# Part of a gated merge computed between the items of the attention outputs, sigmoid by exp and ln

**Profile.** How to read it: one execution, slowest core, us unless ns; L and a number is a source line. 1 busy time by engine, 2 the same in 40 slices (tenths; PEclk the granted TensorE clock), 3 DMA queues, 4 the chain that set the end, 5 groups by cost and what they waited for, 6 DMA issues and landing times.

```text
span 1482.3 us, 21097 instructions; the slowest of 8 cores (1470.1 to 1482.3 us)
## 1 busy us (share of the span) xinstructions
PE 1138.0 (77%) x7648; PEld 629.7 (42%) x7648; DVE 967.5 (65%) x1421; ACT 668.2 (45%) x1148; POOL 126.2 (9%) x175
## 2 busy tenths in 40 slices
PE   0335899178776769999889589639876788999995
PEld 0115754144443544444334475314443563444442
DVE  5979799935445687886658577966444662235456
ACT  2357662436565653333137464445556552222242
POOL 2910000300000020000000000000000000000000
PEclk9756899589996559999999799959988558999998
DMA  9995639981203002367946929611033000259114
GB/s 168 192 140 146 146 78 158 151 128 26 36 15 51 27 16 37 65 93 150 202 88 137 245 57 141 56 35 41 14 43 47 26 12 10 34 102 216 23 58 170
DMA packets 172181, 132.69 MB, mean 90 GB/s; under 512 B 52720, under 2 KB 145456, under 8 KB 171056
## 3 DMA queue, kind: packets, MB, share of 16 engines
q1 hardware_dynamic: 85520, 90.35, 25.6%
q0 software_dynamic: 86560, 41.00, 23.4%
HBM read 132.76 MB, written 39.55 MB: 116 GB/s over the span
## 4 chain that ended last, share of the span: by engine, by line
PE 54%; DVE 24%; ACT 11%; issue 6%; DMA 4%; SPq 0%; DVEq 0%; ACTq 0%
PE ps L1787 13%; PE ps L1851 7%; PE ps L1789 6%; PE ps L1392 4%; PE ps L1385 4%; PE ps L1101 4%; DVE T L1191 3%; DVE T L1193 3%; PE ps L1332 2%; DMA tb_bt<-stg 2%; PE ps L1049 2%; ACT hT L790 2%; DVE T L1192 1%; DVE E L1199 1%; DVE E L1222 1%
## 5 line engine op out<-in xcount | busy, mean ns | idle before, releaser
L1787 PE MATMUL ps<-hT,wbf 128*128 128x512 bf16 x1024 | 246.3, 384 | 15.0 <-DVE tAb L1821 7.9
L1805 ACT ACTIVATE sg<-ps 128x512 f32<-128x512 f32 x128 | 76.4, 597 | 252.1 <-PE ps L1789 248.7
L1787 PEld LDWEIGHTS ps<-hT,wbf 128*128 128x128 bf16 x1024 | 99.3, 99 | 137.1 <-issue 25.6
L1851 PE MATMUL ps<-mg,wbf 128*128 128x512 bf16 x512 | 115.2, 387 | 4.7 <-DVE mg L1822 4.7
L1255 PE MATMUL ps<-hT,wbf 128*128 128x512 bf16 x512 | 111.9, 379 | 0.0
L502 POOL DMA_DIRECT2D wbf<-w_in x42 | 37.1, 885 | 750.5 <-PE ps L1789 323.9
L1817 DVE TENSOR_TENSOR mg<-sg,ps 128x512 bf16<-128x512 f32 x64 | 43.9, 686 | 80.7 <-ACT sg L1805 79.6
L1821 DVE TENSOR_TENSOR tAb<-sg,ps 128x512 f32<-128x512 f32 x64 | 44.0, 687 | 63.5 <-ACT sg L1805 62.6
L1851 PEld LDWEIGHTS ps<-mg,wbf 128*128 128x128 bf16 x512 | 50.8, 99 | 68.1 <-issue 10.0
L1891 DVE SCALAR_TENSOR_TENSOR xo<-ps,gate_l,xo 128x512 f32<-128x512 f32 x64 | 46.8, 747 | 50.0 <-PE ps L1851 49.8
L1101 PE MATMUL ps<-wbf,hT 128*128 128x256 bf16 x512 | 64.3, 289 | 16.9 <-ACT hT L1906 9.8
(11 more groups left out here) (257 smaller groups left out, 2175.5 us busy)
## 6 DMA issues: line engine op xcount, KB each, us to landing
wbf<-w_in POOLq DMA_DIRECT2D x32, 512.0 KB, 9.1
wbf<-w_mod POOLq DMA_DIRECT2D x24, 512.0 KB, 22.5
xt<-x SPq DMA_DIRECT2D x4, 2048.0 KB, 44.9
tb_bt<-stg SPq DMA_DIRECT2D x32, 256.0 KB, 3.2
Bt<-tb_bt SPq DMA_DIRECT2D x8, 1024.0 KB, 9.5
GT<-tb_gt SPq DMA_DIRECT2D x16, 512.0 KB, 6.5
xo<-x SPq DMA_DIRECT2D x4, 2048.0 KB, 25.5
xs_scr<-xo SPq DMA_DIRECT2D x4, 2048.0 KB, 10.3
```

What stands on the lines that cost most here:

```text
L1787: pe.i.matmul(b1[:], wm[:, kt, oc2 * 128:(oc2 + 1) * 128], hTs(kt, tt * 512, 512), start=(kt == 0), stop=(kt == 7))
L1805: s_ma.inc(act.i.activation(SG[q % 2][:], PS[(q % 2) * 2][:], AF.Sigmoid), l, part, b, oc2, tt)
L1851: mm = pe.i.matmul(PS[q % 6][:], wv[oc // 2][:, kt, (oc % 2) * 128:(oc % 2 + 1) * 128], mg[:, kt * T + tt * 512: kt * T + (tt + 1) * 512], ...
```

**Timings so far.**

- time, median of 2 runs: 1483.09 us (1481.16 to 1485.03)
- profiled execution: 1483.31 us, span of its slowest core 1482.3 us
- busy share of the span: PE 77%, DVE 65%, ACT 45%, POOL 9%
- mean granted clock, all cores: 0.849 to 0.854
- layer 0: outputs, merge: from 468.7 to 556.5 us, then to 750.7 us
- layer 1: outputs, merge: from 1151.4 to 1230.8 us, then to about 1397 us
- one item, start to start: 5.49 us with c = 0; 3.44 us with c = 1 in layer 1
- chain that ended last: PE 54%, DVE 24%, ACT 11%

**Reference program.**

```python
h = rmsnorm(x, p['norm_g']) * (1.0 + scale) + shift
proj = h @ p['w_in']              # ... q, k, v, gates, m_a, m_b
y_a = y_a * jax.nn.silu(gate_a)   # branch A
...
o = rmsnorm(o, ...)               # branch B: attention outputs, head by head
y_b = y_b * jax.nn.silu(gate_b)
merged = jax.nn.sigmoid(m_a) * (y_a @ p['w_pa']) + jax.nn.sigmoid(m_b) * (y_b @ p['w_pb'])
x = x + gate * (merged @ p['w_o'])
```

**Change tried.** 24 of the 32 tiles of part 0 move into the attention outputs of both layers, 3 to every 2 items. There they use PSUM banks 2 and 3 alone, so the scores of an item use banks 0 and 1 instead of four banks in turn. Their sigmoid is exp(-ln(1 + exp(-x))) in three ScalarE operations in place, in one buffer. The order of part 0 and of its weight blocks is changed to fit, buffers of the tables are moved and partly folded together, and the 40 tiles left in the merge take the table work in denser steps.

```diff
+    MERGE = [(0, b, oc2, tt) for b, oc2 in ((3, 0), (3, 1), (2, 1), (0, 0), (0, 1), (1, 0), (2, 0), (1, 1)) for tt in range(NTT)]
+    MERGE += [(1, b, oc2, tt) for b in range(4) for oc2 in range(2) for tt in range(NTT)]
+    NQO = 24
+    OUTQ = [[([c * 12 + i * 3 // 2], [c * 12 + i * 3 // 2 + 1] if i % 2 else []) for i in range(8)] for c in range(2)]
...
         def scores(i):
...
-                b = (i * 2 + half) % 4
-                if i >= 2:
-                    pe.wait_ge(s_pm, l, c, i - 2, half)
+                if i >= 1:
+                    pe.wait_ge(s_pm, l, c, i - 1, half)
...
+        def part0(q):
+            part, b, oc2, tt = MERGE[q]
+            wp, wm = pe_w("p0", l, b), pe_w("m0", l, b)
+            if q == 0:
+                pe.wait_ge(s_lgv, l, 1, 1, 3, "KE")
+            else:
+                pe.wait_ge(s_ma, l, q - 1, "e")
+            for kt in range(8):
+                pe.i.matmul(PS[2][:], wm[:, kt, oc2 * 128:(oc2 + 1) * 128], hTs(kt, tt * 512, 512), start=(kt == 0), stop=(kt == 7)) if kt < 7 else s_mm.inc(
+                    pe.i.matmul(PS[2][:], wm[:, kt, oc2 * 128:(oc2 + 1) * 128], hTs(kt, tt * 512, 512), start=False, stop=True), l, q, "m")
+            if q >= 1:
+                pe.wait_ge(s_mv, l, *MERGE[q - 1])
+            for kt in range(4):
+                mm = pe.i.matmul(PS[3][:], wp[:, kt, oc2 * 128:(oc2 + 1) * 128], ya[:, kt * T + tt * 512: kt * T + (tt + 1) * 512], start=(kt == 0), stop=(kt == 3))
+            s_mm.inc(mm, l, part, b, oc2, tt)
...
         for i in range(NI):
             if c == 0:
                 pe_st(l, 1, 2 * i)
+            for q in OUTQ[c][i][0]:
+                part0(q)
             if i + 1 < NI:
                 scores(i + 1)
...
             sums(i)
+            for q in OUTQ[c][i][1]:
+                part0(q)
...
+        def sigmoid(q):
+            if q >= 1:
+                act.wait_ge(s_mv, l, *MERGE[q - 1])
+            s_ma.inc(act.on(act.i.activation(SGo[:], PS[2][:], AF.Exp, scale=-1.0), s_mm, l, q, "m"), l, q, "e")
+            s_ma.inc(act.on(act.i.activation(SGo[:], SGo[:], AF.Ln, bias=ones_f[:, 0:1], scale=1.0), s_ma, l, q, "e"), l, q, "l")
+            s_ma.inc(act.on(act.i.activation(SGo[:], SGo[:], AF.Exp, scale=-1.0), s_ma, l, q, "l"), l, *MERGE[q])
...
+            for q in OUTQ[c][i][0]:
+                sigmoid(q)
             if i >= 1:
                 root(i - 1)
...
             s_oa.inc(act.i.activation(OSQ[i % 2][:], PS[4 + i % 2][:], AF.Square), l, c, *ITEMS[i], "sq")
+            for q in OUTQ[c][i][1]:
+                sigmoid(q)
...
+        def product(q):
+            part, b, oc2, tt = MERGE[q]
+            o = (b * 2 + oc2) * T + tt * 512
+            dve.wait_ge(s_mm, l, *MERGE[q])
+            s_mv.inc(dve.on(v.tensor_tensor(mg[:, o:o + 512], SGo[:], PS[3][:], ALU.mult), s_ma, l, *MERGE[q]), l, *MERGE[q])
+
         masks(0)
         for i in range(NI):
+            if c == 0:
+                dve_st(l, 1, 2 * i)
+            for q in OUTQ[c][i][0]:
+                product(q)
             if i + 1 < NI:
                 masks(i + 1)
-            if c == 0:
-                dve_st(l, 1, 2 * i)
             if i >= 1:
                 scaled(i - 1)
...
+            for q in OUTQ[c][i][1]:
+                product(q)
...
     def steps_at(q):
-        return (q + 1) * 3 // 4
-
-    AFTER = {3: [("K0",)]}
+        return (q + 1 - NQO) * STEP_N // STEP_D
+
+    AFTER = {NQO + 1: [("K0",)]}
...
     def pe_merge(l):
-        pe.wait_ge(s_ov, l, 1, 1, NTT - 1)
-        pe.wait_ge(s_oa, l, 1, 1, NTT - 1, "rt")
+        pe.wait_ge(s_pm, l, 1, NI - 1, 1)
         for q, (part, b, oc2, tt) in enumerate(MERGE):
+            if q < NQO:
+                continue
+            if q == 32:
+                pe.wait_ge(s_ov, l, 1, 1, NTT - 1)
```

More of the change, by code:

```diff
@@ L236, in __init__ @@
             assert r.top <= 210080
[L237 to L241, removed]
+            r = Region(152736)
+            self.ang = self.sc = b("ang", W, F32)
+            assert r.top <= 158080
+            r = Region(193696)
             self.q1, self.q2 = b("q1", 256, F32), b("q2", 256, F32)
-            assert r.top <= 151936
+            r = Region(193696)
+            self.tA = self.tB = b("tA", W, F32)
+            self.mag = b("mag", W // 2, F32)
+            assert r.top <= 201888
             r = Region(160928)
@@ L306, in build @@
     GL = r("GL", T, BF16)
-    nbg = r("nbg", 4, F32)
     VT = [r("VT%d" % c, NT * 256, BF16) for c in range(2)]
@@ L310, in build @@
     CS = [r("CS%d" % d, 512, F32) for d in range(2)]
+    nbg = r("nbg", 4, F32)
     TOT = [[r("TOT%d_%d" % (c, d), NT, F32) for d in range(2)] for c in range(2)]
@@ L326, in build @@
     OSQ = [r("osq%d" % i, 512, BF16) for i in range(2)]
-    ORL = r("orl", 512, F32)
+    SGo = r("sgo", 512, F32)
     ORS = [r("ors%d" % i, 512, F32) for i in range(2)]
@@ L446, in build @@
         for part, (wp, mcol) in enumerate(((w_pa_d, 2576), (w_pb_d, 3600))):
-            for b in range(4):
+            for b in ((3, 2, 0, 1) if part == 0 else range(4)):
                 wblk("p%d" % part, l, b, wp, 4, b * 256, 256)
@@ L485, in w_end @@
             return s_wom, (l, NTT - 1, i * 2 + 1)
-        return s_mm, (l, int(name[1]), i, 1, NTT - 1)
+        return s_mm, (l, int(name[1]), i, 0 if name in ("p0", "m0") and i == 2 else 1, NTT - 1)
     issued = [0]
@@ L708, in sp_xo @@
         if tt == 0:
-            sp.wait_ge(s_mm, l, 0, 3, 1, NTT - 1)
+            sp.wait_ge(s_mm, l, 0, 1, 1, NTT - 1)
         else:
@@ L1595, in scores @@
             for half in range(2):
-                b = (i * 2 + half) % 4
-                if i >= 2:
-                    pe.wait_ge(s_pm, l, c, i - 2, half)
+                if i >= 1:
+                    pe.wait_ge(s_pm, l, c, i - 1, half)
                 elif c == 0:
-                    pe.wait_ge(s_lgv, l, 1, 1, 2 + i, "KE")
+                    pe.wait_ge(s_lgv, l, 1, 1, 2, "KE")
                 else:
-                    pe.wait_ge(s_pm, l, 0, NI - 2 + i, half)
+                    pe.wait_ge(s_pm, l, 0, NI - 1, half)
                 for nl in range(2):
@@ L1606, in scores @@
                         col = (nl * 2 + d) * 128
-                        mm = pe.i.matmul(PS[b][:, col:col + 128], KE[c][d][h2 * 64:(h2 + 1) * 64, n * 128:(n + 1) * 128], QE[c][d][h2 * 64:(h2 + 1) * 64, n * 128:(n + 1) * 128], start=True, stop=True)
+                        mm = pe.i.matmul(PS[half][:, col:col + 128], KE[c][d][h2 * 64:(h2 + 1) * 64, n * 128:(n + 1) * 128], QE[c][d][h2 * 64:(h2 + 1) * 64, n * 128:(n + 1) * 128], start=True, stop=True)
                 s_scm.inc(mm, l, c, i, half)
@@ L1665, in root @@
         def root(i):
-            s_oa.inc(act.on(act.i.activation(ORL[:], PS[on_bank(c, i)][:], AF.Ln, bias=eps_t[:, 0:1], scale=1.0), s_onm, l, c, *ITEMS[i]), l, c, *ITEMS[i], "ln")
             if i >= 2:
@@ L1670, in root @@
                 act.wait_ge(s_ov, l, 0, *ITEMS[NI - 2 + i])
-            s_oa.inc(act.on(act.i.activation(ORS[i % 2][:], ORL[:], AF.Exp, scale=-0.5), s_oa, l, c, *ITEMS[i], "ln"), l, c, *ITEMS[i], "rt")
+            s_oa.inc(act.on(act.i.activation(ORS[i % 2][:], PS[on_bank(c, i)][:], AF.Ln, bias=eps_t[:, 0:1], scale=1.0), s_onm, l, c, *ITEMS[i]), l, c, *ITEMS[i], "ln")
+            s_oa.inc(act.on(act.i.activation(ORS[i % 2][:], ORS[i % 2][:], AF.Exp, scale=-0.5), s_oa, l, c, *ITEMS[i], "ln"), l, c, *ITEMS[i], "rt")
             act.wait_ge(s_oa, l, c, *ITEMS[i], "rt")
+        def sigmoid(q):
[4 more added lines that the diff above has]
+            s_ma.inc(act.on(act.i.activation(SGo[:], SGo[:], AF.Exp, scale=-1.0), s_ma, l, q, "l"), l, *MERGE[q])
         for i in range(NI):
@@ L1702, in masks @@
                     dve.wait_ge(s_om, l, 0, *ITEMS[NI - 2 + i])
-                s_pm.inc(dve.on(v.tensor_tensor(PM[(i * 2 + half) % 4][:], PS[(i * 2 + half) % 4][:], mask4[:], ALU.mult), s_scm, l, c, i, half), l, c, i, half)
+                s_pm.inc(dve.on(v.tensor_tensor(PM[(i * 2 + half) % 4][:], PS[half][:], mask4[:], ALU.mult), s_scm, l, c, i, half), l, c, i, half)
         def scaled(i):
@@ L1762, in dve_gla, with after_q @@
         dve_out(l, 1, tab)
-    MERGE = [(part, b, oc2, tt) for part in range(2) for b in range(4) for oc2 in range(2) for tt in range(NTT)]
+    STEP_N, STEP_D = 1, 1
+    def after_q(n, i):
+        return NQO + 3 * n + 5 + 2 * i
     def steps_at(q):
-        return (q + 1) * 3 // 4
-    AFTER = {3: [("K0",)]}
+        return (q + 1 - NQO) * STEP_N // STEP_D
+    AFTER = {NQO + 1: [("K0",)]}
     for n, (what, b) in enumerate([("B", b) for b in range(8)] + [("Z", b) for b in range(NG[1])]):
         for i in range(2):
-            AFTER.setdefault(4 * n + 7 + 2 * i, []).append((what, b, i))
+            AFTER.setdefault(after_q(n, i), []).append((what, b, i))
     def pe_merge(l):
-        pe.wait_ge(s_ov, l, 1, 1, NTT - 1)
-        pe.wait_ge(s_oa, l, 1, 1, NTT - 1, "rt")
+        pe.wait_ge(s_pm, l, 1, NI - 1, 1)
```

(6 more changed lines are left out.)

**Estimate beforehand.** Outputs were taken as a chain of waits, the merge as TensorE's with VectorE the floor in layer 0. Layer 1 -65 + 36 = -29, layer 0 -49 + 30 - 3 = -22, about -51 us: 1437 us, range 1395 to 1472.

**Effect.** The kernel now needs 1.1% more time.

The changed kernel took 1503.68 us (median of 11 runs) against 1489.29 us for the one before (10 runs); the ratio is 1.0112, 95% interval 1.0078 to 1.0146: the change made the kernel 1.1% slower. The forecast was 1437 us. Some runs in these medians are disturbed, with one die slower; the ratio and its interval leave them out.

A forecast was written before the change was run, and what follows sets the result against it.

The forecast's parts named there:

- In layer 0 VectorE sets the floor, some 145 us remain of 194, and about 49 go: Layer 0's merge: VectorE's 153 us less 24 products of 0.69 leaves 137, so the merge drops only about 49 us.
- 24 tiles of 2.59 us leave TensorE in layer 1, 65 us with the entry wait: Layer 1's merge: 24 x 2.59 = 62 us of TensorE plus about 3 us of entry waiting all go.
- The clock rises in the outputs: Attention outputs: granted clock rises from 0.50, since filled items would be about 80% busy; the item times presume it.
- The rival, a clock that stays low and 1540 us: Outputs: clock stays 0.50, an item costs about 11.3 us, each layer loses some 30; slower had chance 0.07.
- An item takes 7.5 us in the first half and 5.9 in the second: Outputs, with 1.5 tiles per item: about 7.5 us (+2.0) first half; TensorE-bound 5.9 second (+2.5 layer 1, +1.7 layer 0).
- The outputs grow by 36 us in layer 1 and 30 in layer 0, each less 3 for the entry: Attention outputs: longer items add 36 us in layer 1 and 30 in layer 0; about 3 us of merge-entry waiting goes.

**Why the prediction was wrong.**

The main cause of the outcome: in layer 0 the merge gave nothing back, because VectorE, and TensorE behind it, stood 35.9 us waiting for the residual x. Its loads are issued only after table pieces. The change moved the last of these from tile 45 to tile 58 of the merge and left the additions that need x at tiles 51, 56 and 60. With the additions alone moved behind the merge, that merge fell from 194.6 to 147.1 us and the kernel from 1503.7 to 1457.6, 2.1% faster than before the change. A second, smaller cause: between the items of the first half of the outputs, a tile cost almost what it saved in the merge.

Point by point:

- **In layer 0 VectorE sets the floor, some 145 us remain of 194, and about 49 go.** This is the step that failed: the merge took 194.6 us. It left out that the new tile numbers also decide when a queue may ask for x, and that VectorE works through its program in order: it stood 24.0 us before x, and TensorE 24.3 us before the product queued behind. The diff had the pieces' new schedule, and the kernel the untouched 51, 56 and 60. The amount of VectorE's work in the forecast, 137 us, was right (139.7 measured), but not the floor made from it. With the additions moved out, the merge took 147.1 us with 126.4 of VectorE's work in it, 20.7 more than the work, where the forecast allowed 8. That this looks like the forecast's 145 is luck. With the additions in place and x in time, about 159 us are to be expected (an estimate: 194.6 less 35.9); no run has just that.
- **24 tiles of 2.59 us leave TensorE in layer 1, 65 us with the entry wait.** Held: that merge went from 171.2 to 106.5 us, 64.7 against the 62 of the tiles, and the wait of 3.4 us at its entry is gone.
- **The clock rises in the outputs.** Held: the granted clock was 0.84 to 0.98 where it was 0.50. The rival, a clock that stays low and 1540 us, did not come (its own terms give a loss of 41 us in layer 0, not 30, and so about 1550). With tiles between the items of the second half alone, the items without tiles ran at 0.50 and the filled ones at 0.97. The Trainium skill, "TensorE: Matmul & The Clock Gate", part 1, says that the throttled state is the default and that activity releases it; by these numbers the traces agree. The same part gives 426.7 and 215.7 ns from start to start of a matmul of 512 columns at the two clocks; here 12 of them take 2.59 us, 216 ns each.
- **An item takes 7.5 us in the first half and 5.9 in the second.** The first was mis-sized. From the first tile to the thirteenth the first half took 71.2 us, 8.9 an item; the second was close, 12.2 us a pair, 6.1 an item. The forecast followed the waits through a pair but had no lower clock in it: TensorE waited 2.95 us for a state step that stood behind the norm's products on VectorE, and the 7 matmuls after that wait took 3.17 us instead of 1.67. With the state step ahead of the norm's products the first half took 62.8 us, near the 60 forecast. With only the first operation of the sigmoid left it took 64.5.
- **The outputs grow by 36 us in layer 1 and 30 in layer 0, each less 3 for the entry.** They grew by 44.4 and 40.8, so these two terms missed by 11 and 14 us. The first half explains 11 of either.
- The sum: against the forecast layer 0's merge missed by 49 us and the outputs by 25. The forecast had nothing for the stretch between layer 0's merge and layer 1's outputs, which was 7.1 us shorter on these cores, and layer 1's merge gave 2.7 more than its tiles. With both edits, the additions late and the state step first, the kernel took 1440.2 us against the forecast 1437. That is close, but it is another kernel, and the agreement rests in part on the additions having left the merge.

What stays open: between layer 0's merge and layer 1's outputs the mean over the cores was 396.9 us before and 393.1 after the change, with cores of one run up to 7 us apart. The 4.0 us more with the late additions may come from the three additions that VectorE then makes there; neither was taken apart.

The Trainium skill, "DMA: Bandwidth & Descriptors", in the part on the fixed cost of a DMA, says that a wait on a semaphore happens at the issuing sequencer, before dispatch. The trace agrees: the loads of x stand in SyncE's program behind the table's stores, were issued at 748.75 us, 2.6 us after the last store, and x came at 763.69.

**What to carry to other kernels.**

When work moves out of a loop whose iteration numbers also place other work, list everything that is pinned to those numbers, and for each transfer what must finish before it is issued. Then put each consumer of it behind that; one in-order engine that waits at a fixed place stops the work that had no need of the transfer. Work filled into a chain of waits is worth its length only where it does not stand ahead of the step that another engine waits for: in layer 1, 12 tiles brought 16.9 us between items without a state chain (3.4 of them a wait at the merge's entry that went), and 12 more brought 3.4 us between items with one.

**What the runs showed of the hardware.**

After the change, each of the profiled core's six waits of 2.9 to 3.0 us of TensorE for a state step was followed by matmuls of 512 columns at about 427 ns from start to start, the lower clock (1.2 GHz), though the engine had been at the upper one before: 7 of them took 2.97 to 3.17 us instead of 1.67. So that wait cost 1.3 to 1.5 us more than its length. With the state step ahead of the norm's products the wait was 1.55 us, and in layer 0 of the profiled core it was followed once by the lower clock (3.17 us) and twice by the upper one (1.69 and 1.68 us). The pair of items after the lower clock took 16.3 us, the one after the upper clock 14.6.

All eight cores ran the dense merge of layer 1 after the change in 106.5 or 106.6 us, at a granted clock of 0.98 to 1.00: no core was held below the upper clock by the others.
